# Decode rows of a hybrid S5 / SSD / retention decoder step: broadcast by GpSimd instead of transposed by TensorE

### What is the reference?

```python
xn = rmsnorm(h) * norm1_w
u, z, xbc, dt, q, k, v, g, gates = split(xn @ w_in)
# A: S5 scan of u -> gelu -> GLU (w_s5_out: units s5a, s5b)
# B: SSD: conv + silu of x/B/C, then per head
#    S = exp(log_a) * S + v k^T ;  y = S q        (k: B, q: C, 4 groups of 128)
# C: retention: rotary q, k (4 heads of 128), then per head
#    S = gamma * S + v k^T ;       y = S q
h += (sum of sigmoid(gate_i) * branch_i) @ w_out
h += relu(rmsnorm(h) @ w_mlp_up)**2 @ w_mlp_down
```

### What was edited?

The 32 fills a layer of `spread` are gone, and the banks of all later fills move accordingly. DVE copies the 8 samples' queries and keys (retention behind the rotary, SSD's C and B) into two tiles of 64 columns; PE turns each with one transpose into 64 rows (fill `rows`, behind dt); ACT copies them to SBUF and issues their DMA to a scratch tensor in DRAM, and behind the S5 state stores the loads that bring them back as one row of 2048 elements for two samples, in partitions 0, 32, 64 and 96 (the last two SSD samples' with a load in reto's head). POOL then broadcasts one row of 1024 elements a sample to all partitions (`spread_row`): 0 to 7 as the steps go on, 8 and 9 behind the last retention output, 10 and 11 behind s5b, 12 to 15 behind the last mask. ACT's products and DVE's reductions read these tiles in SBUF. Four state places replace three; the fourth is the tile for the end states. Retention's pair sums go from POOL to DVE, behind the gate products of s5b. Unit reto is drained into g instead of u. Many semaphores are counted over both layers instead of being held once a layer.

```diff
-                    def spread(name, column):
-                        o = open_fill(name)
-                        for j in range(4):
-                            mm = pe.transpose(o[:, j * P:(j + 1) * P], column(j).to_broadcast([P, P]), ident)
-                        close_fill(mm, name)
...
+                    def sample_rows():
+                        pe.wait_ge(s["picked"], PER_LAYER["picked"] * (lyr + 1))
+                        o = open_fill("rows")
+                        pe.transpose(o[0:64, 0:P], picked[0], ident)
+                        close_fill(pe.transpose(o[0:64, P:2 * P], picked[1], ident), "rows")
...
-                    unit("s5a", u, ready="gelu_done", before=ret_sample("s5a"))
-                    unit("s5b", u, before=ret_sample("s5b"))
+                    unit("s5a", u, ready="gelu_done")
+                    unit("s5b", u)
...
-                        if m % 2:
-                            spread_ssd(m // 2)
...
-                    unit("gate2", xn, before=lambda b: spread_ssd(4 + b // 2) if b % 2 == 0 else None)
+                    unit("gate2", xn)
...
+                        if n >= 4:
+                            act.wait_ge(s[f"dec_out{n % 4}"], PER_LAYER["dec_out0"] * lyr + 16 * (n // 4))
+                        elif n == 3:
+                            act.wait_ge(s["st_out"], 16)
+                        act.dma_start(dec[n % 4], states["rs"[n // 8]][0][n % 8]).then_inc(s[f"dec_in{n % 4}"], 16)
...
+                    def keep_rows():
+                        filled(act, "rows")
+                        is_drained(copy(rows, bank("rows")[0:64, 0:2 * P].rearrange("p (a b) -> p a b", a=2)), "rows")
+                        drained(act, "rows")
+                        act.dma_start(scratch[lyr].rearrange("w b k n -> (b k) w n"), rows)\
+                           .then_inc(s["rows_out"], 16)
+                    def load_rows():
+                        act.dma_start(ret_rows, scratch[lyr, 0].rearrange("(q b) k n -> q (b k n)", q=4))\
+                           .then_inc(s["rows_in"], 16)
+                        act.dma_start(ssd_rows, scratch[lyr, 1, 0:6].rearrange("(q b) k n -> q (b k n)", q=3))\
+                           .then_inc(s["rows_in"], 16)
...
-                        filled(act, f"{pfx}kb{b}")
+                        act.wait_ge(s["spread"], PER_LAYER["spread"] * lyr + n + 1)
                         if n >= 2:
-                            drained(act, f"{'rs'[(n - 2) // 8]}qb{(n - 2) % 8}")
+                            advanced(n - 1)
                         for blk in range(NB):
-                            ins = copy(outer[:, b % 2, blk, :], bank(f"{pfx}kb{b}")[:, c:c + P], vcol(blk, b))
+                            ins = copy(outer[:, b % 2, blk, :], spread_of(n)[:, keys + blk // 2, :], vcol(blk, b))
...
                     for k in range(NB):
                         rotary(k)
+                    dve.wait_ge(s["rope_done"], PER_LAYER["rope_done"] * (lyr + 1))
+                    dve.wait_ge(s["conv_silu"], PER_LAYER["conv_silu"] * (lyr + 1))
+                    for i, src in enumerate((qk[:, :, SEQ:TOK], xc[:, 8:CB, SEQ:TOK])):
+                        V.tensor_copy(picked[i].rearrange("p (b k) -> p k b", k=NB), src).then_inc(s["picked"], 1)
...
-                            ins = V.tensor_tensor_reduce(outer[:, b % 2, blk, :], dec[:, place, blk, :],
-                                                         bank(f"{pfx}qb{b}")[:, c:c + P], 1.0, 0.0, ALU.mult, ALU.add,
+                            ins = V.tensor_tensor_reduce(outer[:, b % 2, blk, :], dec[place][:, blk, :],
+                                                         spread_of(n)[:, queries + blk // 2, :], 1.0, 0.0, ALU.mult, ALU.add,
                                                          ys[:, blk, b:b + 1])
...
+                        if k >= 4:
+                            hh = k - 4
+                            dve.wait_ge(s["retsq"], 2 * hh + 2)
+                            V.tensor_tensor(sq8[:, 2 * hh, :], sq8[:, 2 * hh, :], sq8[:, 2 * hh + 1, :], ALU.add)\
+                                .then_inc(s["pair_sums"], 1)
...
+                    def spread_row(n):
+                        if n >= 2 and n < 8:
+                            pool.wait_ge(s["advanced"], PER_LAYER["advanced"] * lyr + n - 1)
+                        elif n >= 12:
+                            pool.wait_ge(s["advanced"], PER_LAYER["advanced"] * lyr + n - 3)
+                        q, o = ((n // 2, O_SC), ((n - 8) // 2 + 1, O_DTS), (0, O_DTS))[(n >= 8) + (n >= 14)]
+                        o += n % 2 * NB * P
+                        G.partition_broadcast(spread_of(n).rearrange("p k n -> p (k n)"),
+                                              arena[32 * q:32 * q + 1, o:o + NB * P]).then_inc(s["spread"], 1)
+                        pool.wait_ge(s["spread"], PER_LAYER["spread"] * lyr + n + 1)
+                    def back_to_products():
+                        chain.link(G.tensor_tensor(fin[:, 7:8], eps, eps, ALU.add))
+                    pool.wait_ge(s["newst_ready"], 1)
+                    pool.wait_ge(s["rows_in"], PER_LAYER["rows_in"] * lyr + 32)
+                    for n in range(8):
+                        spread_row(n)
+                    filled(pool, "ry3")
+                    spread_row(8)
+                    spread_row(9)
+                    pool.wait_ge(proj_filled, block_at(lyr, "s5b") + 8)
+                    spread_row(10)
+                    spread_row(11)
+                    back_to_products()
                     for hd in range(HEADS):
...
-                    add_pairs("ssdsq")
+                    pool.wait_ge(s["exp_masked"], PER_LAYER["exp_masked"] * lyr + 16)
+                    pool.wait_ge(s["rows_in"], PER_LAYER["rows_in"] * lyr + 48)
+                    for n in range(12, 16):
+                        spread_row(n)
+                    back_to_products()
+                    add_pairs()
```

More of the change, by code:

```diff
@@ L155, in mixer_fills @@
         + [f for hf in range(2) for f in ([f"K{hf}"] + [f"Y{hf}{i}" for i in range(4)])]
-        + ["nss", "nsp", "dt"]
+        + ["nss", "nsp", "dt", "rows"]
         + [f"rv{i}" for i in range(4)]
         + ["rs0", "rs1", "rk0", "rk1", "ry0", "rs2", "ry1", "rs3", "ry2", "ry3", "rst0", "rst1"]
-        + [f for b in range(8) for f in (f"rkb{b}", f"rqb{b}")] + [f"rn{h}" for h in range(4)]
+        + [f"rn{h}" for h in range(4)]
         + ["sc"] + [f"sv{i}" for i in range(4)] + ["sb0", "sb1"]
@@ L163, in mixer_fills @@
                                          + ([f"ss{(m + 1) // 2}"] if m % 2 and m < 7 else [])
-                                         + ([f"sa{m + 1}"] if m < 7 else [])
-                                         + ([f"skb{m // 2}", f"sqb{m // 2}"] if m % 2 else []))] + ["sy7"]
-        + [f for b in range(4, 8) for f in (f"skb{b}", f"sqb{b}")] + [f"sn{h}" for h in range(4)]
+                                         + ([f"sa{m + 1}"] if m < 7 else []))] + ["sy7"]
+        + [f"sn{h}" for h in range(4)]
         + ["sst0", "sst1", "n2"]
@@ L349, in build_trunk @@
         seg, ex = view(O_SEG, 2, SCORE_W), view(O_EXP, 2, SCORE_W)
-        dec = view(O_DEC, 3, NB, P)
         outer = view(O_TMP, 2, NB, P)
         stout = view(O_STOUT, NB, P)
+        dec = [view(O_DEC + i * NB * P, NB, P) for i in range(3)] + [stout]
+        rows = view(O_STOUT + 640, 2, P, p1=64)
+        picked = [small[:, 0:64], view(O_PRM + PR_VS, 64)]
+        ret_rows = arena[0:P:32, O_SC:O_SC + 2 * NB * P]
+        ssd_rows = arena[32:P:32, O_DTS:O_DTS + 2 * NB * P]
+        last_rows = arena[0:1, O_DTS:O_DTS + 2 * NB * P]
+        ret_kq, ssd_kq = view(O_VW, 2, NB, P), [view(O_QK, 2, NB, P), view(O_U, 2, NB, P)]
         zg = view(O_ZG, NB, TOK)
@@ L358, in build_trunk, with spread_of @@
         gam = retention_gammas()
+        def spread_of(n):
+            return ret_kq[:, n % 2, :, :] if n < 8 else ssd_kq[n // 2 % 2][:, n % 2, :, :]
         def vec(name, lyr):
@@ L1247, in in_reto @@
                             outer_products(8 + b // 2, ssd_v)
-                    drain_unit(lyr, "reto", lambda b, ps: copy(u[:, b, :], ps), before=in_reto)
+                    drain_unit(lyr, "reto", lambda b, ps: copy(g[:, b, :], ps), before=in_reto)
                     def gate2_block(b, ps):
-                        act.wait_ge(s["gates_m"], 9 + b)
+                        act.wait_ge(s["gates_m"], PER_LAYER["gates_m"] * lyr + 9 + b)
                         return tanh(zr[:, b, :], ps)
@@ L1284, in at_up @@
                         if (j, b) == (0, 1):
-                            for place in range(3):
-                                act.wait_ge(s[f"dec_out{place}"], 16 * len(range(place, 16, 3)))
+                            for place in range(4):
+                                act.wait_ge(s[f"dec_out{place}"], PER_LAYER["dec_out0"] * (lyr + 1))
                         if not prep_next:
@@ L1753, in mixer @@
                         advance(b, ret_gamma)
```

(2 more changed lines are left out.)

91 lines of the change are left out of this document (44 added, 47 removed).

### Where does the old version spend its time?

One profiled execution on the slowest core, in us unless ns is written; L12 is line 12 of the kernel. 1 busy time (PEld: TensorE's weight loads), 2 busy tenths in 40 slices (PEclk: granted clock), 3 DMA queues, 4 the chain that ended last, 5 costly groups with the idle time before them and its releaser, 6 DMA issues.

```text
span 1616.9 us, 20672 instructions
## 1 busy us (share of the span) xinstructions
PE 1574.7 (97%) x8006; PEld 1340.3 (83%) x8006; DVE 746.9 (46%) x2246; ACT 447.8 (28%) x1171; POOL 144.2 (9%) x260
## 2 busy tenths in 40 slices
PE   7999989999999999999999999999999999999998
PEld 6888878888778888888888888888887888888886
DVE  3968954464666321552116549627466742111001
ACT  2125324633233222200011352463323322111001
POOL 0004800000110000000000055000002000000000
PEclk9999969999999999999999999999999999999999
DMA  9434413376366447634454444336835844444441
GB/s 275 130 100 131 133 52 105 105 236 210 105 200 207 144 151 174 149 131 139 147 156 133 129 125 139 104 92 190 247 113 152 243 148 139 146 154 152 135 155 53
DMA packets 293685, 239.75 MB, mean 148 GB/s; under 512 B 31870, under 2 KB 292590, under 8 KB 293374
## 3 DMA queue, kind: packets, MB, share of 16 engines
q1 hardware_dynamic: 208816, 197.89, 39.7%
q10 hardware_dynamic: 84772, 40.55, 9.1%
HBM read 217.69 MB, written 20.99 MB: 148 GB/s over the span
## 4 chain that ended last, share of the span: by engine, by line
PE 84%; DVE 12%; ACT 2%; issue 1%; ACTq 1%; DMA 0%; DVEq 0%
PE psum L542 57%; PE psum L860 14%; PE psum L566 2%; PE psum L640 2%; DVE arena L1676 2%; ACT arena L902 1%; PE psum L621 1%; PE psum L623 1%; PE psum L620 1%; PE psum L510 1%; DVE arena L1603 1%; DVE arena L1682 1%; DVE arena L1554 1%; PE psum L686 0%; PE psum L665 0%
## 5 line engine op out<-in xcount | busy, mean ns | idle before, releaser
L542 PE MATMUL psum<-arena 128*128 128x264 f32 x4864 | 1107.4, 387 | 0.0
L542 PEld LDWEIGHTS psum<-arena 128*128 128x128 f32 x4864 | 920.1, 190 | 163.3 <-issue 0.8
L902 ACT ACTIVATE arena<-psum 128x264 f32<-128x264 f32 (+14 forms) x490 | 192.0, 414 | 428.2 <-PE psum L542 281.5
L860 PE MATMUL psum<-arena 128*128 128x264 f32 x1024 | 229.6, 385 | 0.0
L860 PEld LDWEIGHTS psum<-arena 128*128 128x128 f32 x1024 | 193.7, 189 | 34.9
L902 ACT ACTIVATE arena<-arena 128x264 f32<-128x264 f32 (+1 forms) x48 | 33.3, 694 | 262.8 <-DVE arena L1909 219.8
L1896 DVE SCALAR_TENSOR_TENSOR arena<-psum,rstd 128x264 f32<-128x264 f32 x64 | 27.5, 433 | 160.1 <-PE psum L542 159.9
L1676 DVE SCALAR_TENSOR_TENSOR arena<-arena 128x128 f32<-128x128 f32 x256 | 71.5, 352 | 61.9 <-ACT arena L902 61.9
L1909 DVE TENSOR_TENSOR arena<-arena,psum 128x264 f32<-128x264 f32 x16 | 6.9, 431 | 197.4 <-PE psum L860 197.4
L1317 ACT ACTIVATE arena<-arena 128x264 f32<-128x264 f32 x64 | 27.1, 425 | 190.5 <-DVE arena L1896 187.0
L902 ACT ACTIVATE arena<-psum,arena 128x128 f32<-128x128 f32 x256 | 69.7, 389 | 34.1 <-DMA out_new_ret_s<-arena 22.3
(11 more groups left out here) (233 smaller groups left out, 1237.9 us busy)
## 6 DMA issues: line engine op xcount, KB each, us to landing
arena<-in_w_in SPq DMA_DIRECT2D x80, 1024.0 KB, 5.3
arena<-in_w_mlp_up SPq DMA_DIRECT2D x32, 1024.0 KB, 5.3
arena<-in_w_mlp_down SPq DMA_DIRECT2D x32, 1024.0 KB, 4.9
arena<-in_w_s_out SPq DMA_DIRECT2D x16, 1024.0 KB, 5.4
arena<-in_state_ret ACTq DMA_DIRECT2D x16, 512.0 KB, 5.2
out_new_ret_s<-arena ACTq DMA_DIRECT2D x16, 512.0 KB, 5.7
arena<-in_state_ssd ACTq DMA_DIRECT2D x16, 512.0 KB, 4.9
arena<-in_w_ret_out SPq DMA_DIRECT2D x8, 1024.0 KB, 5.0
```

The lines of the kernel that those rows point to most:

```text
L542: mm = pe.matmul(banks[b % 4][:, 0:TOK], ring[:, c, k, (b % 2) * P:(b % 2) * P + P], rhs[:, k, :], start=(k == 0), stop=(k == 7))
L860: mm = pe.matmul(banks[(2 * j + b) % 4][:, 0:TOK], ring[:, c, k, b * P:(b + 1) * P], hid[:, 8 * c + k, :], start=(c == 0 and k == 0), stop ...
L902: return nc.scalar.activation(out, in_, ACT.Copy, scale=scale)
```

### How fast was the old version?

| | |
|---|---|
| time, median of 3 runs (lowest to highest) | 1619.5 us (1618.8 to 1621.34) |
| profiled execution, its own time | 1618.82 us |
| its span | 1616.9 us |
| PE busy | 1574.7 us (97%) |
| DVE / ACT / POOL busy | 746.9 / 447.8 / 144.2 us |
| mean granted PE clock | 0.988 |

### What was expected?

TensorE (PE), 84% of the chain, was taken to set the end; -27.9 - 6.3 - 5.5 + 0.4 + 0.5 + 1.2 + 2.0 + 4.0 = -31.6 from 1618.8 gave 1587.2 us, with 8 in 10 from 1579 to 1611.

### Faster or slower?

New time over old: 0.9777, so faster.

The changed kernel takes 1582.6 us (median of 4 runs, 1581.8 to 1585.7) against 1619.2 (the median with a fourth run of the kernel before): ratio 0.9777, 95% interval 0.9759 to 0.9794, so 36.5 us less; the prediction was 1587.

What follows compares the result with a forecast made beforehand.

Steps and rivals of the forecast that it cites:

- (a): In the retention and SSD decodes of both layers the transposes of L640 leave PE's queue: 27.9 us less.
- (b): PE's wait at the first retention samples goes, with layer 0's low clock behind it: 6.3 us less together.
- (e): Broadcasts: stall in s5a, 2.0 us more, and late end of retention decode, 4.0 more, both layers; gate2's switch hidden.
- (c): PE's waits in reto on VectorE's reduction go: 5.5 us less taken, of 6.3 at most.
- (d): New copies, DMA issues and row loads on VectorE's and ScalarE's queues: 0.5 and 1.2 us more.
- X: GpSimd's switch between products and broadcasts, taken as 6.6 us, in s5a starting only once the rows have landed.
- lock-out rival: Retention decode: VectorE stands still for every broadcast, 10 us a layer instead of 3, 1601 us; chance 0.15.
- The mask loop: Rival in reto: none of (c) comes back and transpose groups turn into waits, 12.5 us less gain, about 1600; chance 0.08.
- PE's time was the time: Its opposite was the rival: PE's freed time returns as waits for weights, 1618 us; chance 0.02.
- The dear switch: Rival in s5a: PE stalls and its clock drops, 35 us in all at X = 11.5, no change; 1634 at 15.1; chance 0.11.

Runs made afterwards that it cites:

- run 6: Kernel after with ScalarE's two softplus exponentials issued ahead of the copies of ry0 to ry3: 1580.9 us, 0.9758 of the kernel before.
- run 4: Kernel after with only retention samples broadcast by GpSimd, SSD's rows again spread by TensorE's transposes: 1600.0 us, 0.9882 of the kernel before.
- run 3: Kernel after with every broadcast issued twice: 1592.9 us, 0.9838 of the kernel before.
- run 7: Kernel after with three state buffers instead of four: 1601.1 us, 0.9879 of the kernel before.
- run 12: Kernel before with four state buffers instead of three and nothing else changed: 1619.6 us, 1.0004 of the kernel before.
- run 2: Kernel after with a GpSimd product between SSD broadcasts 12 and 13, two more switches in each layer's gate2: 1606.0 us, 0.9909 of the kernel before.
- run 1: Kernel after with one GpSimd product between the wait on the rows and each layer's first broadcast: 1586.0 us, 0.9794 of the kernel before.
- run 10: Kernel after with VectorE's scan fill ahead of the rotary and the pick of the decode rows: 1567.3 us, 0.9682 of the kernel before.
- run 8: Kernel after with one library for products and broadcasts, so that GpSimd never switches: 1584.3 us, 0.9780 of the kernel before.

### Why the prediction came out right, and where it did not

Its own terms against the two profiled executions:

| stretch, both layers | predicted | measured |
|---|---|---|
| s5a to the retention means: (a) -13.9, (b) -6.3, (e) +6.0 | -14.2 | -18.5 |
| reto and gate2: (a) -13.9, (c) -5.5 | -19.4 | -17.9 |
| rows on PE +0.4, (d) +1.7 | +2.1 | +1.3 |
| everything else | 0 | +2.0 |
| sum | -31.6 | -33.1 |

The first row is 71.9 to 61.8 in layer 0 and 70.2 to 61.8 in layer 1; the second, up to the SSD means, 8.9 us in each layer. "Everything else" is mostly L524's wait, 2.5 us longer in this one run. That the sum comes so near is in part luck: (e) was charged 4.5 us too much, and (c) and "everything else" gave back 3.5.

**(a), (b)** held: L640 is gone, the blocks follow each other, the clock behind s5a's start stays up.

**(c)** was 4.0 us instead of 5.5. The two-block period fell from 12.81 to 10.84 us, 2.0 of the 2.1 us forecast. What is lost is lost at the end of reto, where the last two masks come late one after the other. PE's head outputs of the last pair, before and after:

```profile
470.97 0.66 PE L795 MATMUL psum<-arena 128*64 128x256 f32 x4
...
457.29 0.62 PE L797 MATMUL psum<-arena 128*64 128x256 f32 x2 [0.33 <-POOL arena L2053]
...
458.15 0.65 PE L797 MATMUL psum<-arena 128*64 128x256 f32 x2
```

From the start of reto's last block to what follows these outputs it was 4.5 us and is 5.8, in both layers, of which the list of waits shows 0.3. The masks have no slack left, as the prediction read from the earlier trace rows.

**(d)** had the right size, but one part was called covered that is not. The row loads push the softplus chain back, "which (e) covers": VectorE's first update was to wait for the first outer products until 330.6 anyway. The switch turned out to be over, so nothing covered the chain, and run 6 shows that it is PE's wait in s5a. Run 4, which issues one row load less, agrees: its first update comes 13.6 us behind the start of s5a instead of 14.3, and PE does not wait there. The broadcasts themselves add 1.2 us to the chain (L1760 and L1761 above), which the prediction has at nothing.

**(e)**, the first stall, has the right size (1.5 for 2.0 us) for a wrong reason, which is luck. The step that failed is "X starts only once the rows have landed": the switch stands ahead of both waits, so it was over before the rows came. X itself, taken as 6.6, is 5.9 to 10.8 us, and in gate2 the estimate of the margin was good: X was 9.81, block 0 was drained at 472.0, PE wanted it at 473.3, and 10.2 was the limit given.

For X the Trainium skill (GPSIMD Engine Reference, 2.1 Instruction dispatch) has about 6 us for the first call to a freshly loaded kernel, with no instruction in the profile. The lowest rows here agree (5.93 and 6.17 us); others are up to 10.8, and the measurement decides.

**(e)**, the decode's end, was sized +4.0 and measured 0: it ends 50.7 us behind the start of s5a (369.4 less 318.66), 57.3 is what PE can bear. Two numbers were off against each other. The DMA engines were taken at 306 GB/s when full and moved 347 to 348; and the broadcasts, taken as harmless to VectorE, take 1.0 us of each update, 4.4 us a sample instead of 3.4. With that, VectorE's pace sets most of the end (it waits 2.3 of 36 us for ACT) and the lock-out rival was true in its mechanism. It was priced at 6.3 us a sample, with the broadcast at 2.7 and VectorE stopped for all of it; run 3 (5.4 to 5.6 us a sample) shows where it starts to reach PE.

The Trainium skill (SBUF — State Buffer, "Who interferes with whom") says that a VectorE instruction with two SBUF inputs contends with a GpSimd instruction that reads SBUF. The trace agrees: beside a broadcast of 1.40 us VectorE's eight instructions lose 0.98. Whether it is the row read or the rows written that stops them, no run separates.

The largest error is in a sentence that cost nothing: "four state buffers instead of three only let loads start one sample earlier". Without the fourth buffer 17 of the 36.5 us are lost (run 7). The trace of before showed it, in ACT's timeline, which I had not read:

```profile
362.86 0.37 ACT L902 ACTIVATE arena<-psum,arena 128x128 f32<-128x128 f32 x1 [1.27 <-DMA out_new_ret_s<-arena]
371.49 0.63 ACT L902 ACTIVATE arena<-psum,arena 128x128 f32<-128x128 f32 x2 [5.45 <-DMA out_new_ret_s<-arena]
```

ACT waited for a store in front of its drains already; PE, 7 us a layer slower with its transposes, did not feel it (run 12). Without the transposes it does (run 7).

**The rivals.** The mask loop did not keep the time (run 4: 17.4 us come back). PE's time was the time: what it freed came off, and none of its waits names weights. The dear switch is a true mechanism (run 2), but its 35 us needed a switch that starts behind the rows and takes 11.5 us. In run 1 it does start there, takes 6.2 and 7.1 us, and PE waits 1.5 us more in all. Its price of the clock, taken from the wait in layer 0, belongs to that place (run 10: some 9 us; run 2: 2.5). The other parts of the change, reto's other place and the semaphores counted over both layers, were not run alone, so what they are worth by themselves is not shown.

### What carries over to other kernels?

A resource that costs nothing today (a third buffer, a wait on a quiet engine) is priced against the kernel as it will be: when the bounding engine gets faster in a stage (here 71.9 to 61.8 us), read the waits of the engine that drains it, for DMA completions above all. A cost that is called covered needs the cover checked too, for when the cover goes the cost is the next bound. And a switch of GpSimd between products and broadcasts was free here because it began behind the last instruction of the other kind and enough idle time followed; where it begins is read from its own row.

### What was not expected of the hardware?

- The switch shows as MODIFY_POOL_CONFIG on POOL's queue, of 20 ns at most ahead of a broadcast and some 127 ahead of a product, and then as idle time put down to "issue": 5.9 to 10.8 us in these runs, and none with one library (run 8).
- The granted clock behind a wait of PE differs by place: behind 6.2 us in layer 0 it stayed at 0.50 for some 24 us, behind 7.5 us in gate2 until about 6 us into the work. Why was not tried.
- With state loads, state stores and weights mixed the DMA engines moved 347 and 348 GB/s in two windows of 10 us (350 to 370), at shares of 1.14 and 1.13.
- A broadcast also delays VectorE instructions outside the state update: L1769, on 16 partitions, takes 1.36 us beside one (run 1) and 0.35 alone (the kernel after).
